# Norm gains applied at the eviction of the transposed tokens, sums closed bank by bank, router logits from the raw residual

## What was changed

- The gains of the norms come in as columns (`gcol`, one column per chunk of 128 features) and are multiplied in when the transposed tokens leave their banks. The gain of the router's input goes into the router's weights once.
- Seam before the dense FFN: the raw residual is transposed in halves, between the last bank of the attention's output and the first matmuls of the gate; the inverse root is the scale of silu and of the gating product.
- Seam before the recurrent block: the last output piece is multiplied bank after bank, and each bank is added when it is closed. VectorE scales one block, ScalarE the other; the split goes by chunks.
- Seam before the experts: the last output piece goes bank by bank, the logits are made from the raw residual by blocks of tokens, the root multiplies only the difference of the two top logits. The low halves of the rows are made after the one-hot columns, and the gathers are reordered.
- Filler: none at the first seam (24 before), 14 for 24 at the second, and 0, 8 and 3 for 24, 20 and 12 at the third. The decay chain moves forward in the attention part.

```diff
+            def xt_gain(g, chunks, banks, count):          # ScalarE
+                for c in chunks:
+                    act.wait_ge(xt_ps, count + c + 1)
+                    o = 256 * (c // len(banks))
+                    nc.scalar.activation(xt_hi[:, c, :], ps[:, banks[c % len(banks)], o:o + 256], ACT.Copy,
+                                         scale=gcol[:, g + c:g + c + 1]).then_inc(xt_hi_ok, 1)
...
-                    nc.scalar.activation(act_f[:, b, 0:cols], ps[:, b, 0:cols], ACT.Silu).then_inc(fs, 1)
+                    nc.scalar.activation(act_f[:, b, 0:cols], ps[:, b, 0:cols], ACT.Silu,
+                                         scale=rstd[:, b:b + 1]).then_inc(fs, 1)
...
+            nc.scalar.activation(hn[:, 1, :], xres[:, 1, :], ACT.Copy, scale=rstd[:, 1:2]).then_inc(hn_act, 1)
+            xt_gain(G_MIX1, range(8), range(8), 16)
...
-            norm(2)
+            variance(2)
+            inverse_root(2)
+            V.tensor_scalar(hn[:, 0, :], xres[:, 0, :], rstd[:, 0:1], None, ALU.mult).then_inc(hn_ready, 1)
...
             build_onehot(slots[:, :, 0:1], link)
-            lo_upto(P_MOE + 1)
+            dve.wait_ge(h_hi_ok, 2)
+            for j in range(2):
+                o = slice(512 * j, 512 * j + 512)
+                for b in range(NB):
+                    V.tensor_tensor(h_lo[:, b, o], hn[:, b, o], h_hi[:, b, o].bitcast(F32),
+                                    ALU.subtract).then_inc(h_lo_ok, 1)
...
+            def down_bank(n, bank, k, ah, al, subs, last):   # TensorE
+                wh, wl = (w.rearrange("p (s n) -> p s n", s=2) for w in piece(n))
+                b, half = divmod(k, 2)
+                t, o = slice(P * b, P * b + P), slice(512 * half, 512 * half + 512)
+                for s, sub in enumerate(subs):
+                    ins = mm3(ps[:, bank, :], ah[:, sub, t], al[:, sub, t], wh[:, s, o], wl[:, s, o], False, s == 1)
+                ins.then_inc(piece_used if last else sum_ps, 1)
...
-            keep_warm(2, 24)
-            transpose_hn(range(4), 0, norm=1)
-            pe.wait_ge(xt_lo_ok, 10)
+                if b == 0:
+                    ins.then_inc(sum_ps, 1)
+                    pe.wait_ge(x_ready, 2)
+                    transpose_x(range(4))
+                else:
+                    ins.then_inc(piece_used, 1)
...
-            keep_warm(0, 24)
-            transpose_hn(range(4), 0, norm=2)
+            keep_warm(0, 14)
+            transpose_lru()
...
-            keep_warm(0, 24)
-            transpose_hn(range(4), 0, norm=3)
+            pe.wait_ge(yl_ok, RB // 2)
+            for k in range(3):
+                down_bank(P_MOE - 1, 2 + k, k, yT_hi, yT_lo, (RB - 2, RB - 1), False)
+            pe.wait_ge(x_ready, 10)
+            transpose_block(0, (0, 1))
+            down_bank(P_MOE - 1, 5, 3, yT_hi, yT_lo, (RB - 2, RB - 1), True)
...
+            logits(0, range(2))
+            pe.wait_ge(x_ready, 12)
+            transpose_block(1, (6, 7))
+            logits(0, range(2, KC))
             pe.wait_ge(xtf_a, 2)
             pe.wait_ge(xtf_d, 2)
+            logits(1, range(KC)).then_inc(log_ps, 1)
-            keep_warm(0, 20)
+            keep_warm(0, 8)
...
-            keep_warm(0, 12)
+            keep_warm(0, 3)
...
+            gather(h_hi, M0, 0)
             pe.wait_ge(h_lo_ok, 2)
+            gather(h_lo, GB + 1, 0)
+            gather(h_hi, M1, 1)
+            pe.wait_ge(h_lo_ok, 4)
+            gather(h_lo, UB + 1, 1)
```

More of the change, by code:

```diff
@@ L237, in build_trunk @@
         lamj = work[:, 10152:10216]
+        g_rows = work[0:4 * KC, 10624:10752]
         o_sq = gain[:, :].rearrange("p (b h e) -> p b h e", b=NB, h=4)
@@ L390, in _ @@
                 pool.dma_start(rel_in[0:BUCKETS, :], rel_bias).then_inc(in_table, 16)
+                for k, a in enumerate((norm_mix, norm_ffn)):
+                    pool.dma_start(g_rows[2 * KC * k:2 * KC * k + 2 * KC, :],
+                                   a.rearrange("t (c p) -> (t c) p", p=P)).then_inc(in_g, 16)
                 rows = [(conv_w[0, j].rearrange("(n p) -> n p", p=P), RB) for j in range(4)]
@@ L576, in _ @@
             xt_split(6, (2, 3), 4)
-            hi_upto(16)
-            act.wait_ge(dl_ok, 1)
-            nc.scalar.activation(lt[:, 1, :], lt[:, 0, :], ACT.Exp, scale=-1.0).then_inc(de_ok, 1)
+            hi_upto(P_FFN + 1)
+            act.wait_ge(gcol_ok, 1)
+            xt_gain(G_FFN0, range(4), X_BANKS, 8)
+            square_sums(1)
+            xt_gain(G_FFN0, range(4, 8), X_BANKS, 8)
             hi_upto(P_FFN + 2)
-            square_sums(1)
             root(1)
-            xt_split(8, range(4), 0)
             def aT_split_hi(k, subs):
@@ L610, in _ @@
             root(2)
-            xt_split(12, range(4), 0)
+            act.wait_ge(rstd_ok, 3)
+            nc.scalar.activation(hn[:, 1, :], xres[:, 1, :], ACT.Copy, scale=rstd[:, 1:2]).then_inc(hn_act, 1)
+            xt_gain(G_MIX1, range(8), range(8), 16)
             def recurrence_gates(j):
@@ L657, in _ @@
                 hi_upto(P_OUT + j + 2)
-            hi_upto(P_MOE - 1)
-            square_sums(3)
-            root(3)
[L663 to L668, removed]
+            hi_upto(P_MOE)
+            nc.scalar.activation(warm[:, 3:4], nt[:, 0:1], ACT.Sqrt)
+            act.wait_ge(xt_ps, 25)
+            copy(xtf[:, 0:4, 0:P], ps[:, 0, :].rearrange("p (c t) -> p c t", c=4)).then_inc(xtf_a, 1)
+            square_sum(3, 0)
+            square_sum(3, 1)
+            act.wait_ge(xt_ps, 26)
+            copy(xtf[:, 0:4, P:S], ps[:, 6, :].rearrange("p (c t) -> p c t", c=4)).then_inc(xtf_a, 1)
+            root(3)
             for b in range(NB):
+                act.wait_ge(hn_ready, 4 + b)
                 copy(h_hi[:, b, :], hn[:, b, :]).then_inc(h_hi_ok, 1)
@@ L673, in _ @@
             nc.scalar.activation(rt_b[8][:, :, 1:2], rt_b[8][:, :, 0:1], ACT.Exp).then_inc(gexp_ok, 1)
[L674 to L681, removed]
+            hi_upto(P_MOE + 2)
+            for j, b in enumerate((M0, M1)):
+                act.wait_ge(gat_ps, 2 * j + 1)
+                copy(xt_hi[:, 4 * j:4 * j + 4, 0:P], ps[:, b, :].rearrange("p (c t) -> p c t", c=4)).then_inc(gat_hi, 1)
+                hi_upto(P_MOE + HR - 1)
             def expert(p):
@@ L773, in lo_upto, with rsqrt, variance, inverse_root @@
                     done[0] += 1
[L775 to L783, removed]
+            def rsqrt(out, var, root_of, tmp, last=None):
+                link(V.reciprocal(out, root_of))
+                link(V.tensor_tensor(tmp, out, out, ALU.mult))
+                link(V.tensor_tensor(tmp, tmp, var, ALU.mult))
+                link(V.tensor_scalar(tmp, tmp, -0.5, 1.5, ALU.mult, ALU.add))
+                if last is None:
+                    link(V.tensor_tensor(out, out, tmp, ALU.mult))
+                else:
+                    V.tensor_tensor(out, out, tmp, ALU.mult).then_inc(rstd_ok, 1)
+                    dve.wait_ge(rstd_ok, last)
+            def variance(t):
                 dve.wait_ge(sq_ready, 2 * t + 2)
                 V.tensor_scalar(nt, ss, 1.0 / D, 1e-6, ALU.mult, ALU.add).then_inc(var_ready, 1)
+            def inverse_root(t):
                 dve.wait_ge(var_ready, t + 1)
                 dve.wait_ge(root_ready, t + 1)
-                rsqrt(rstd, nt, sd, ntmp)
-                dve.wait_ge(in_gain, 16 * (t + 1))
+                rsqrt(rstd, nt, sd, ntmp, t + 1)
+            def norm(t, gains):
+                variance(t)
+                inverse_root(t)
+                dve.wait_ge(in_gain, 16 * gains)
                 for b in range(NB):
@@ L792, in norm, with xt_gain @@
                                            ALU.mult, ALU.mult).then_inc(hn_ready, 1)
+            def xt_gain(g, chunks, banks, count):
+                for c in chunks:
+                    dve.wait_ge(xt_hi_ok, count + c + 1)
+                    o = 256 * (c // len(banks))
+                    V.scalar_tensor_tensor(xt_lo[:, c, :], ps[:, banks[c % len(banks)], o:o + 256],
+                                           gcol[:, g + c:g + c + 1], xt_hi[:, c, :].bitcast(F32),
+                                           ALU.mult, ALU.subtract).then_inc(xt_lo_ok, 1)
             def xt_split(count, banks, c0):
@@ L851, in head_norm, with add_to_x @@
                 ins.then_inc(on_ready, 1)
[L853 to L862, removed]
+            def add_to_x(bank, b, half):
+                xs = xres[:, b, 512 * half:512 * half + 512]
+                V.tensor_tensor(xs, xs, ps[:, bank, :], ALU.add).then_inc(x_ready, 1)
+            norm(0, 1)
             lo_upto(0)
@@ L945, in _ @@
             V.tensor_scalar(decay2, lt[:, 4, :], -8.0, None, ALU.mult).then_inc(decay_in, 1)
+            dve.wait_ge(gcol_ok, 1)
+            V.tensor_tensor(rw[:, :, :], rw[:, :, :], gcol[:, G_FFN1:G_FFN1 + KC].unsqueeze(2).to_broadcast([P, KC, E]),
+                            ALU.mult).then_inc(rw_ok, 1)
+            k_evac(11, 3)
+            lo_upto(12)
+            mask(6)
```

(180 more changed lines are left out.)

105 lines of the change are left out of this document (51 added, 54 removed).

## What the kernel has to compute

```python
def rmsnorm(x, g, eps=NORM_EPS):
    xf = x.astype(jnp.float32)
    y = xf * lax.rsqrt(jnp.mean(xf * xf, axis=-1, keepdims=True) + eps)
    return (y * g.astype(jnp.float32)).astype(x.dtype)

def swiglu(t, wg, wu, wd):
    return (jax.nn.silu(t @ wg) * (t @ wu)) @ wd
...
    # layer 0: x += diff_attention(rmsnorm(x, norm_mix[0])); x += swiglu(rmsnorm(x, norm_ffn[0]), ...)
    # layer 1: x += rglru_block(rmsnorm(x, norm_mix[1]));    x += moe_swiglu(rmsnorm(x, norm_ffn[1]), ...)
    # moe: logits = h @ router; the two largest of 8 per token, softmax of the two; expert SwiGLUs weighted by it
    # out = rmsnorm(x, norm_final)
```

## The kernel as it stood

| what | before |
|---|---|
| time, median of 3 | 1463.6 us (1462.75 to 1465.06) |
| the profiled execution | 1464.19 us, span 1462.2 us |
| TensorE, share of the span | 96% (filler counts as busy) |
| VectorE / ScalarE | 78% / 64% |
| chain of waits, TensorE's share | 88% |
| granted TensorE clock, mean | 0.986 |
| granted clock, 461 to 491 us, DMA share | 0.88, 0.36 |
| granted clock, 596 to 715 us (one expert), DMA share | 1.00, 0.99 |
| four adds to `xres` at 350.19 us | 2.48 us |
| two scalings into `hn` at 355.38 us | 2.48 us |
| decay chain, VectorE, from 141.01 us | to 144.93 us |
| VectorE idle before 105.96 us | 4.51 us |

### Profiler output for the unedited kernel

How to read it: one execution, slowest core, us unless ns; L and a number is a source line. 1 busy time by engine, 2 the same in 40 slices (tenths; PEclk the granted TensorE clock), 3 DMA queues, 4 the chain that set the end, 5 groups by cost and what they waited for, 6 DMA issues and landing times.

```text
span 1462.2 us, 18423 instructions
## 1 busy us (share of the span) xinstructions
PE 1405.8 (96%) x6865; PEld 1180.5 (81%) x6865; DVE 1137.0 (78%) x1007; ACT 935.3 (64%) x729; POOL 46.9 (3%) x52
## 2 busy tenths in 40 slices
PE   6997999999989999999999999999999999999996
PEld 5886788887977888888888888888888888888885
DVE  5667554455876689989888898898898988889886
ACT  5554433443674576867777777777676777777764
POOL 3000000000000000000000000000000000000000
PEclk9997999999999899999999999999999999999999
DMA  9524355564339499999999999999999999999992
GB/s 283 171 87 158 127 190 179 195 223 144 130 116 345 158 335 393 367 386 401 350 389 390 359 368 398 374 364 389 411 342 385 399 350 387 389 362 376 388 375 89
DMA packets 147498, 439.45 MB, mean 301 GB/s; under 512 B 7240, under 2 KB 30368, under 8 KB 147456
## 3 DMA queue, kind: packets, MB, share of 16 engines
q1 hardware_dynamic: 143680, 426.53, 77.7%
q0 software_dynamic: 3776, 12.34, 3.0%
HBM read 430.97 MB, written 7.88 MB: 300 GB/s over the span
## 4 chain that ended last, share of the span: by engine, by line
PE 88%; DVE 6%; ACT 2%; DMA 1%; issue 1%; SPq 0%; DVEq 0%; POOL 0%; ACTq 0%; POOLq 0%
PE ps L1261 83%; PE ps L1591 2%; DVE w_lo L1146 1%; DMA w_ring<-in_attn_w_qkv_dram 1%; DVE w_lo L771 1%; PE ps L1315 1%; DVE hn L791 1%; DVE xres L857 1%; DMA work<-rel_scratch 0%; PE ps L1638 0%; PE ps L1481 0%; ACT w_hi L456 0%; DVE work L1027 0%; PE ps L1511 0%; DVE xt_lo L797 0%
## 5 line engine op out<-in xcount | busy, mean ns | idle before, releaser
L456 ACT ACTIVATE w_hi<-w_ring 128x2048 fp32r<-128x2048 f32 x256 | 487.6, 1916 | 206.5 <-PE ps L1261 194.8
L1146 DVE TENSOR_TENSOR w_lo<-w_ring,w_hi 128x2048 fp32r<-128x2048 f32 x191 | 434.0, 2287 | 71.5 <-ACT w_hi L456 71.4
L1261 PE MATMUL ps<-w_hi,xt_hi 128*128 128x512 f32 (+1 forms) x1152 | 453.1, 393 | 8.2 <-DVE xt_lo L797 5.9
L1261 PE MATMUL ps<-w_hi,xt_lo 128*128 128x512 f32 (+1 forms) x1152 | 448.1, 389 | 0.0
L1261 PE MATMUL ps<-w_lo,xt_hi 128*128 128x512 f32 (+1 forms) x1152 | 448.0, 389 | 0.0
L1261 PE MATMUL ps<-w_hi,split 128*128 128x512 f32 x1152 | 358.0, 392 | 7.4 <-DVE split L1037 4.1
L456 ACT ACTIVATE w_hi<-work 128x2048 fp32r<-128x2048 f32 x144 | 275.3, 1917 | 114.1 <-PE ps L1261 114.1
L1146 DVE TENSOR_TENSOR w_lo<-work,w_hi 128x2048 fp32r<-128x2048 f32 x141 | 320.8, 2287 | 35.0 <-ACT w_hi L456 34.3
L1261 PEld LDWEIGHTS ps<-w_hi,xt_hi 128*128 128x128 f32 x1152 | 218.4, 190 | 53.2 <-DVE xt_lo L797 6.6
L1261 PEld LDWEIGHTS ps<-w_hi,split 128*128 128x128 f32 x1152 | 215.6, 188 | 55.4 <-issue 7.9
L1261 PEld LDWEIGHTS ps<-w_lo,xt_hi 128*128 128x128 f32 x1152 | 218.3, 189 | 45.1
(11 more groups left out here) (244 smaller groups left out, 720.7 us busy)
## 6 DMA issues: line engine op xcount, KB each, us to landing
w_ring<-in_moe_w_up_dram SPq DMA_DIRECT2D x72, 1024.0 KB, 8.1
w_ring<-in_moe_w_down_dram SPq DMA_DIRECT2D x72, 1024.0 KB, 6.5
work<-in_moe_w_gate_dram SPq DMA_DIRECT2D x64, 1024.0 KB, 7.8
w_ring<-in_moe_w_gate_dram SPq DMA_DIRECT2D x48, 1024.0 KB, 7.1
work<-in_moe_w_up_dram SPq DMA_DIRECT2D x40, 1024.0 KB, 7.6
work<-in_moe_w_down_dram SPq DMA_DIRECT2D x40, 1024.0 KB, 6.6
w_ring<-in_attn_w_qkv_dram SPq DMA_DIRECT2D x12, 1024.0 KB, 8.6
w_ring<-in_ffn_w_gate_dram SPq DMA_DIRECT2D x11, 1024.0 KB, 5.1
```

The source lines that it names most:

```text
L456: return nc.scalar.activation(out, in_, ACT.Copy)
L1146: V.tensor_tensor(w_lo[:, half_slot(n), :], land(n), w_hi[:, half_slot(n), :].bitcast(F32), ALU.subtract).then_inc(lo_ready, 1)
L1261: ins = T.matmul(acc, stationary, moving, start=start and k == 0, stop=stop and k == 2)
```

## A guess before measuring

TensorE was taken to bound the kernel nearly everywhere except at three seams between layers. Gains of 8.4, 3 and 13 us were summed to 24 us, less 2 us for the clock, predicting 1442 us, range 1437 to 1451.

## On the chip

The kernel now needs 1.4% less time.

| | before | after |
|---|---|---|
| median of 5 runs | 1464.59 us (1462.75 to 1465.06) | 1444.03 us (1436.59 to 1446.69) |
| ratio, 95% interval | | 0.9856 (0.9834 to 0.9877) |
| the profiled execution, its span | 1464.19 us, 1462.2 us | 1436.59 us, 1434.4 us |
| mean granted clock, profiled execution | 0.986 | 0.989 |
| mean granted clock, all five | | 0.989, 0.984, 0.984, 0.983, 0.986 |

The change is 20.6 us faster by the medians. The traced execution is the quickest of the five, and 28 us faster than that of the kernel before; the median run keeps less.

A forecast was written before the change was run, and what follows sets the result against it.

The forecast's parts named there:

- First seam: Between attention and dense FFN: the 10.2 us matmul hole keeps only sixteen transposes, about 1.8 us, gaining 8.4 us.
- The decay chain moved forward: In the attention part: about 4 us of VectorE work falls into a 4.51 us idle gap and costs nothing.
- Second seam: Before the recurrent block: three sums, one square and parallel scalings shorten the 9.7 us hole, less per-chunk eviction; 3 us.
- Third seam: Before the experts: logits no longer wait for the norm, count matmuls for less filler; first expert matmul 13 us earlier.
- Weights in place for an earlier expert: At the start of the experts: the pieces needed first should be loaded, since weight loads idle before it; no size given.
- The clock: In the expert's first matmuls: with less filler more of them run slowly, costing 2 us.
- The rival: After each seam: thinner filler drops the clock for tens of microseconds while expert 0 awaits weights; 1467 us, slower 0.03.

## Looking back

### Why the prediction was right

The main cause of the measured gain is that the three seams between layers lost 27.4 us in the trace: 10.3, 3.1 and 14.0 us. Sums, norm, transposes and router logits, which had stood one behind the other between the last real matmul and the next, now overlap matmuls or are gone. The median run gained 20.6 us in one comparison (1464.59 to 1444.03 us) and 23.4 in another (1464.29 to 1440.92 us). The forecast was 1442 us, from 24 us at the seams and 2 us given back by the clock. That it came within 2 us of the median is in part luck: the seams gave 3.4 us more than counted, and the median run kept 4 to 7 us less than the traced, quickest one, where 2 us had been taken off.

- **First seam, forecast 8.4 us: right in cause and size.** The stretch around it shrank from 50.49 to 40.19 us, 10.3 us. About 1.6 us of that is clock: the matmuls ahead of the seam ran 1.8 us longer than at full clock before (12.79 us for 48, where 24 take 5.48) and 0.2 us longer after. Two other traces with the changed first seam, in which those matmuls also began at the low clock, have 41.8 us, 8.7 us less than before. These 8.7 us split in two. With the last add, its square and the root put back in front of the transposes, under 14 fillers, the stretch was 4.5 us longer than with the change at like clock. The other 4.2 us are a remainder and not a run of their own; the traces price three adds that now overlap matmuls at 1.8 us and the scaling pass that no longer exists at 2.5 us.
- **The decay chain moved forward, a dozen small VectorE steps of 4 us, forecast to cost nothing: right.** VectorE's idle time at that place fell from 4.51 to 0.81 us, and from the first matmuls of attention to the copy behind the gap both traces take 64.62 us (41.34 to 105.96 and 40.24 to 104.86).
- **Second seam, forecast 3 us: right in size, 9.70 to 6.60 us, but one term was wrong.** The sum was 1.9 us for three adds, 1.2 us for one square and 1.2 us for two scalings side by side, less an amount without a number for eviction chunk by chunk. The chains of before and after, from the end of the last matmul:

```profile
350.19 2.49 DVE xres L857 x4
352.70 1.16 ACT hn L479 x2
355.38 2.49 DVE hn L791 x2
...
339.34 0.70 DVE xres L893
340.07 1.16 ACT hn L485 x2
342.75 0.77 DVE hn L1029
```

  The adds gave 1.8 us. The square gave nothing: one square of 1.16 us stands behind the last add in both kernels, and the other overlapped the adds already. From the scaling to the first matmul it is 3.2 us (342.75 to 345.94) instead of 4.5 (355.38 to 359.86), 1.3 us less. The 3 us came out because the unnumbered part made up for the square.
- **Third seam, forecast 13 us: right, 14.0 us.** Counted from the last matmul, the logits are read after 6.5 us instead of 15.3, the count matmul comes after 9.5 instead of 21.4, and the first expert matmul after 14.9 instead of 28.9. Logits held back until both scaled blocks were there, under 18 fillers, made the seam 4.4 us longer. The old filler around the routing made it 2.8 us longer, and thin filler alone, in the kernel before, made the whole 2 to 3 us faster (1460.4 us, ratio 0.9984). The other 6.8 us are a remainder, with the three adds that now overlap matmuls in it (1.8 us).
- **Weights in place for an earlier expert: right.** The expert part took 939.3 us after and 941.0 us before, so nothing of the seams was given back to transfers.
- **The clock, forecast to cost 2 us in the expert's first matmuls: wrong place and mis-sized.** In all six traces with the changed dataflow the expert's first 96 matmuls took 21.8 to 21.9 us, where the kernel before took 23.6 us, so there the clock gave 1.7 us instead of costing any. It costs elsewhere, and differently from run to run. The changed kernel's ten runs spread from 1436.6 to 1446.7 us, their clocks from 0.989 to 0.983, and eight of the ten clocks are at 0.986 or less. With 20 and 12 fillers around the routing all nine runs (four of them with 24 at the second seam too) have clocks of 0.987 to 0.991. The five with the second seam left thin have nearly the same mean time (1442.0 against 1442.2 us), although the seam was 2.8 us longer. So in the changed kernel the thin filler around the routing loses on average 2 to 3 us, about all that it gains; in the kernel before, thin filler kept a gain of 2 to 3 us (1463.6 to 1460.4 us by the medians, 0.9984 by the ratio).
- **Where the low runs of the changed kernel lose their time stays open:** no trace caught one. The only slow trace with thin filler, of the kernel before at 1465.48 us, has half clock for about 17 us from 478 us, in the routing and the first expert matmuls, and the gathers at 7.06 instead of 3.52 us. But against the trace of the same kernel with the old filler its third seam is still 1.8 us shorter; what is longer is the recurrent block, by 3.3 us, and the second seam, by 0.8 us.
- **The rival, a clock low for tens of microseconds after each seam and 1467 us, did not come.** The longest stretch at half clock around a seam that a trace with thin filler shows is those 17 us, and the slowest run of the changed kernel took 1446.69 us.

The Trainium skill, "TensorE: Matmul & The Clock Gate", Part 1, says that the array's clock has two levels, 1.2 and 2.4 GHz, and that the number of slow matmuls differs from run to run of one kernel. Both agree with these runs: in windows of 1 us around the routing the clock stands at 0.50 or 1.00, except where it changes within one, and one kernel's mean clock ranged over 0.983 to 0.989.

### What to carry to other kernels

Where a seam between layers is a line of small steps, ask of each step what the next matmul needs: a norm's root can be applied after the product, its gain on the transposed side where features are partitions, and a sum can close bank by bank. Shortening a seam and thinning its filler are two changes; measure them apart, and read the spread and the mean clock of several runs beside the median, since a trace of one run may be the lucky one. Cut a slow trace into the same stretches as a fast one before saying where it is slow: the most striking low stretch of the clock need not be the one that cost the time. An edit that delays work and fills the delay with filler changes two things, and its time can stay the same while the path grew by 4 us.

### What was not expected of the hardware

- In all eight traces the clock dropped to half while the router's logits ran or within 1 us of their end, although TensorE was busy by the profile while they ran. In the kernel before, the logits' 32 matmuls of 8 columns each run from 471.50 to 476.80 us; about 1 us of idle time and the transposes stand ahead of them, the clock falls at about 473.3 us and is back at 480.1 us. From 475 to 481 us it is 0.57, at 6.00 us busy of 6.00.
- In the changed kernel and its variants the clock stayed at half there for 6.4 to 6.8 us with 8 fillers behind the logits (three traces), and for 3.4 us with 20 behind them or 18 ahead of them (three traces). The kernel before had 20 behind them and stayed at half for 6.8 us all the same, and for 17 us with 8.
- Without any filler at the first seam the clock there was no worse: 1.00 from 146 to 153 us, as the matmuls run on.
